# The second mixer's value projection as seven half-size products

## What was changed

The 512x1024 by 1024x1024 product for v is taken as a two by two block product in seven products of half size instead of eight (7 x 24 = 168 matmuls of 512 columns, before 192). Products 0 and 1 and 6 use the turned activations as they stand. Products 2 to 5 use four sums of quarters of the activations, which VectorE forms out of high and low parts, ScalarE rounds to a high part, and VectorE subtracts to a low part. Four sums of weight quarters are formed in DRAM by eight DMAs on GpSimd's queue. The weights are now 14 slabs of 12 matmuls each. Keys and queries of the first pair are multiplied between products 1 and 2, into banks 2 and 3. The parts of v are put together by copies of ScalarE and eight additions of VectorE. GpSimd keeps the low parts of the weight slabs.

```diff
+            v_op_high(0)                      # ScalarE
+            act.wait_ge(slab_done, v_slab_end(1))
+            v_copy("x", 0)
+            v_copy("x", 1)
+            v_op_high(1)
+            v_high(0, 1)
+            v_high(1, 2)
+            v_op_high(2)
             k_high(0)
-            split_hi(RPA_KQ + RING)
+            v_split(2, 3)
+            v_op_high(3)
             q_high(0)
-            split_hi(RPA_KQ + 1 + RING)
+            v_split(3, 5)
+            act.wait_ge(slab_done, v_slab_end(2))
+            v_copy("y", 4)
+            v_copy("y", 5)
+            v_split(5, 7)
...
             feed_forward(0, FFN_IN[0])        # GpSimd
+            for step in range(len(SUM_STEPS)):
+                v_block_sum(step)
             root(1, 0)
...
-            for n in range(RPA_V, RPA_KQ):
-                split_lo(n + RING)
+            for n in range(RPA_KQ0, RPA_V2 + 2):
+                split_lo(n)
...
             nc.gpsimd.memset(r_b[:, :, :, 0:2 * P], 0.0).then_inc(bias_zeroed, 1)
             pool.wait_ge(far_full, 16)
             bias_relative(0)
+            for n in range(RPA_V2 + 2, RPA_KQ + RING):
+                split_lo(n)
...
+            dve.wait_ge(turned_lo[1], 2 * TILES)          # VectorE
+            own(nc.vector.tensor_tensor(v1, a21_hi, a22_hi, ALU.subtract))
+            own(nc.vector.tensor_tensor(v1, v1, a21_lo, ALU.add))
+            nc.vector.tensor_tensor(v1, v1, a22_lo, ALU.subtract).then_inc(term_sum, 1)
+            dve.wait_ge(term_sum, R_TERMS + 1)
+            own(nc.vector.tensor_tensor(v2, v1, a11_hi, ALU.subtract))
+            nc.vector.tensor_tensor(v2, v2, a11_lo, ALU.subtract).then_inc(term_sum, 1)
+            dve.wait_ge(term_sum, R_TERMS + 2)
+            v_op_low(0)
+            own(nc.vector.tensor_tensor(v3, v2, a12_hi, ALU.add))
+            nc.vector.tensor_tensor(v3, v3, a12_lo, ALU.add).then_inc(term_sum, 1)
+            dve.wait_ge(term_sum, R_TERMS + 3)
+            dve.wait_ge(slab_done, v_slab_end(1))
+            dve.wait_ge(part_copied, R_PARTS + 2)
+            v_add(0, None, "z", ALU.add)
+            v_add(1, None, "z", ALU.add)
+            v_op_low(1)
+            own(nc.vector.tensor_tensor(v4, a11_hi, a21_hi, ALU.subtract))
+            own(nc.vector.tensor_tensor(v4, v4, a11_lo, ALU.add))
+            nc.vector.tensor_tensor(v4, v4, a21_lo, ALU.subtract).then_inc(term_sum, 1)
+            dve.wait_ge(term_sum, R_TERMS + 4)
+            v_low(0, 1)
+            v_low(1, 2)
+            v_op_low(2)
             k_low(0)
+            v_op_low(3)
             q_low(0)
...
-            token_major(2, RPA_V, lambda half, t: RPA_V_BANKS[4 * half + t], behind_ln=1)      # TensorE
+            pe.wait_ge(turned_lo[1], TILES)
+            v_multiply(0)
+            turn_normed(1, 2)
+            v_multiply(1)
             for piece in kq_pieces(0):
                 kq_piece(*piece)
+            for p in range(2, PRODUCTS):
+                if p < PRODUCTS - 1:
+                    pe.wait_ge(term_lo, R_TERMS + p - 1)
+                if 3 <= p <= 5:
+                    pe.wait_ge(part_copied, R_PARTS + 2 * (p - 2))
+                if p == PRODUCTS - 1:
+                    pe.wait_ge(k_lo_done, 1)
+                    pe.wait_ge(q_lo_done, 1)
+                v_multiply(p)
             pieces = [piece for p in range(1, RPA_PAIRS) for piece in kq_pieces(p)]
             for piece in pieces[:LEAD]:
                 kq_piece(*piece)
             done = LEAD
-            pe.wait_ge(v_lo_done, 2 * TILES)
+            pe.wait_ge(part_merged, R_PARTS + 2 * TILES)
```

More of the change, by code:

```diff
@@ L67 @@
 MORE_RAWS = 2
+TAIL = 4
 GLA_V = 0
@@ L83 @@
 RPA_V = FFN_OUT[0] + DOWN
-RPA_KQ = RPA_V + KD
+RPA_KQ0 = RPA_V + TAIL
+RPA_V2 = RPA_KQ0 + 2
+RPA_KQ = RPA_V2 + 2 * 5 - 2
 RPA_OUT = RPA_KQ + 2 * RPA_PAIRS
@@ L102, in early_of, with v_product @@
             return n - b
+    return None
+def v_product(n):
+    if RPA_V <= n < RPA_KQ0:
+        return (n - RPA_V) // 2
+    if RPA_V2 <= n < RPA_KQ + 2:
+        return (n - RPA_V2) // 2 + 2
     return None
@@ L293, in build_program @@
         t4_sum = sb_at("t4_sum", [P, KD // 2, SEQ // 2], F32, prod_at)
+        v_ops = [halves_at(f"v_op{i}", [P, KD // 2, SEQ // 2], region + hi * KB, region + lo * KB)
+                 for i, (hi, lo) in enumerate(((48, 52), (56, 60), (68, 72), (88, 92)))]
         EARLY_TOKS, LATE_TOKS = slice(0, SEQ // 2), slice(SEQ // 2, SEQ)
@@ L413, in build_program @@
         half_prod = [sem(f"half_prod{n}") for n in range(2)]
-        tok_done = {n: sem(f"tok_done{n}") for n in (0, 2)}
+        tok_done = {0: sem("tok_done0")}
         tok_out = [sem(f"tok_out{n}") for n in range(3)]
@@ L430, in build_program @@
         qk_scaled = sem("qk_scaled")
[L431 to L436, removed]
+        proj_blocks = sem("proj_blocks")
+        term_sum = sem("term_sum")
+        term_hi = sem("term_hi")
+        term_lo = sem("term_lo")
+        part_copied = sem("part_copied")
+        part_merged = sem("part_merged")
         zeroed = sem("zeroed")
@@ L509, in build_program, with kq_bank, kq_slab, v_slab_end @@
         V_HEADS = HALF // RPA_D
-        RPA_V_BANKS = [4, 5, 0, 1, 2, 3, 6, 7]
+        R_TERMS, R_PARTS, R_STEPS = 4, len(R_QUARTERS), len(SUM_STEPS)
+        V_BANKS = {"x": (4, 5), "y": (6, 7), "z": (0, 1), "w": (2, 3)}
+        KQ0_BANK = 2
+        def kq_bank(p, is_q):
+            return KQ0_BANK + is_q if p == 0 else is_q
+        def kq_slab(p, is_q):
+            return RPA_KQ0 + is_q if p == 0 else RPA_KQ + 2 * p + is_q
+        def v_slab_end(p):
+            return RPA_V + 2 * p + 2 if p < 2 else RPA_V2 + 2 * (p - 2) + 2
+        def v_quarter(quarter, part):
+            t, half = R_QUARTERS[quarter]
+            return r_v[:, t, V_HEADS * half:V_HEADS * (half + 1), part, :]
+        def v_total(quarter):
+            t, half = R_QUARTERS[quarter]
+            return v_sum[:, t, V_HEADS * half:V_HEADS * (half + 1), 1, :]
+        def v_bank(b, quarter):
+            return bank[V_BANKS[b][R_QUARTERS[quarter][0] % 2]][:, :].rearrange("p (h d) -> p h d", d=RPA_D)
         def blocks_of(n0, j):
@@ L604, in _ @@
                     if p in SUM_READY:
-                        sp.wait_ge(r_blocks, 16 * SUM_READY[p])
+                        sp.wait_ge(proj_blocks, 16 * SUM_READY[p])
                     array, which = SOURCES[p]
                     sp.dma_start(raw_pair(slot).rearrange("p a c -> p (a c)"), a["r_" + array][which]).then_inc(raw_full[slot], 16)
+                    continue
+                if v_product(n) is not None:
+                    p = v_product(n)
+                    if p in SUM_READY:
+                        sp.wait_ge(proj_blocks, 16 * R_STEPS + 16 * SUM_READY[p])
+                    array, which = SOURCES[p]
+                    sp.dma_start(raw_pair(slot).rearrange("p a c -> p (a c)"), a["v_" + array][which]).then_inc(raw_full[slot], 16)
                     continue
@@ L754, in down_projection @@
                 square(ln, 3)
+                split_hi(RPA_KQ0)
+                split_hi(RPA_KQ0 + 1)
                 turned_high(ln, 2, banks)
+                split_hi(RPA_V2)
+                split_hi(RPA_V2 + 1)
                 turned_high(ln, 3, banks)
@@ L914, in r_op_highs @@
                 for i in range(3):
-                    act.wait_ge(r_op_sum, i + 1)
-                    nc.scalar.activation(r_ops[i]["hi"][:, :, :], r_ops[i]["sum"][:, :, :], ACT.Copy).then_inc(r_op_hi, 1)
+                    act.wait_ge(term_sum, i + 1)
+                    nc.scalar.activation(r_ops[i]["hi"][:, :, :], r_ops[i]["sum"][:, :, :], ACT.Copy).then_inc(term_hi, 1)
             token_major(0, GLA_V, lambda half, t: 4 * half + t, lambda half, t, b: nc.scalar.activation(
@@ L997, in _ @@
             load_gb(0)
-            act.wait_ge(r_op_lo, 4)
+            act.wait_ge(term_lo, 4)
             r_copy("x", 6)
@@ L1098, in _, with v_op_high, v_copy, v_high @@
             load_bias(1)
-            token_major(2, RPA_V, lambda half, t: RPA_V_BANKS[4 * half + t], lambda half, t, b: nc.scalar.activation(
-                r_v[:, t, V_HEADS * half:V_HEADS * (half + 1), 0, :], b[:, :].rearrange("p (h d) -> p h d", d=RPA_D), ACT.Copy))
+            def v_op_high(i):
+                act.wait_ge(term_sum, R_TERMS + i + 1)
+                nc.scalar.activation(v_ops[i]["hi"][:, :, :], v_ops[i]["sum"][:, :, :], ACT.Copy).then_inc(term_hi, 1)
+            def v_copy(b, quarter):
+                nc.scalar.activation(v_total(quarter), v_bank(b, quarter), ACT.Copy).then_inc(part_copied, 1)
+            def v_high(quarter, merges):
+                act.wait_ge(part_merged, R_PARTS + merges)
+                nc.scalar.activation(v_quarter(quarter, 0), v_total(quarter), ACT.Copy).then_inc(tok_out[2], 1)
+            def v_split(first, end):
+                for slab in range(first, end):
+                    split_hi(RPA_V2 + slab)
+            v_op_high(0)
```

(133 more changed lines are left out.)

42 lines of the change are left out of this document (22 added, 20 removed).

## The computation

```python
def rpa_mixer(x, w_in, rel_bias, w_out):
    q, k, v = jnp.split(x @ w_in, 3, axis=-1)     # w_in: 1024 x 3072, so v = x @ (1024 x 1024)
    ...                                           # 16 heads of 64, softmax over the key band
    o = lax.map(one_chunk, jnp.arange(nc))
    return o @ w_out
```

## Where the time went without the edit

| what | value |
|---|---|
| median of three runs | 1125.68 us |
| the profiled execution | 1125.79 us |
| its span | 1124.0 us |
| TensorE (PE) busy | 1113.3 us, 99% |
| VectorE (DVE) busy | 867.2 us, 77% |
| ScalarE (ACT) busy | 582.8 us, 52% |
| GpSimd (POOL) busy | 360.6 us, 32% |
| share of PE in the chain that ended last | 97% |

### Its profile

How to read it: one execution, slowest core, us unless ns; L and a number is a source line. 1 busy time by engine, 2 the same in 40 slices (tenths; PEclk the granted TensorE clock), 3 DMA queues, 4 the chain that set the end, 5 groups by cost and what they waited for, 6 DMA issues and landing times.

```text
span 1124.0 us, 17952 instructions
## 1 busy us (share of the span) xinstructions
PE 1113.3 (99%) x6516; PEld 975.4 (87%) x6516; DVE 867.2 (77%) x1333; ACT 582.8 (52%) x948; POOL 360.6 (32%) x248
## 2 busy tenths in 40 slices
PE   9999999999999999999999999999999999999997
PEld 7888888989999998888887878778989999998886
DVE  6777673788999996997604676757879999979987
ACT  4455653345555555555525565762445555556553
POOL 1752325053333322000545443550423333330001
PEclk9999999999999999999999999999999999999999
DMA  6858724176898846664332212142159879817551
GB/s 228 248 158 237 272 78 151 62 245 182 251 295 207 241 125 259 207 208 147 107 113 75 95 47 95 48 150 76 38 208 281 222 249 283 215 75 299 197 187 75
DMA packets 38091, 194.87 MB, mean 173 GB/s; under 512 B 3329, under 2 KB 7553, under 8 KB 23953
## 3 DMA queue, kind: packets, MB, share of 16 engines
q1 hardware_dynamic: 19904, 125.41, 31.2%
q0 software_dynamic: 11648, 54.53, 19.1%
q10 hardware_dynamic: 6480, 14.17, 3.6%
HBM read 192.00 MB, written 59.77 MB: 224 GB/s over the span
## 4 chain that ended last, share of the span: by engine, by line
PE 97%; DVE 1%; issue 1%; ACT 0%; DVEq 0%; POOL 0%; POOLq 0%; ACTq 0%
PE bank L2230 26%; PE bank L2232 26%; PE bank L2231 26%; PE bank L2404 6%; PE bank L2402 3%; PE bank L2718 2%; PE bank L2702 2%; PE bank L2261 1%; PE bank L2313 1%; PE bank L2739 1%; PE bank L2738 1%; PE bank L2551 1%; DVE s_w_lo L1418 1%; PE bank L2544 0%; PE bank L2559 0%
## 5 line engine op out<-in xcount | busy, mean ns | idle before, releaser
L1249 POOL TENSOR_TENSOR s_w_lo<-s_raw,s_w_hi 128x1024 fp32r<-128x1024 f32 x54 | 140.6, 2623 | 143.9 <-ACT s_w_hi L656 143.8
L656 ACT ACTIVATE s_w_hi<-s_raw 128x1024 fp32r<-128x1024 f32 x113 | 117.7, 1057 | 99.2 <-PE bank L2232 80.8
L1286 POOL TENSOR_TENSOR s_w_lo<-s_raw,s_w_hi 128x512 fp32r<-128x512 f32 x36 | 67.0, 1862 | 237.0 <-ACT s_w_hi L788 237.0
L2230 PE MATMUL bank<-s_t_both,s_w_hi 128*128 128x512 f32 (+1 forms) x400 | 142.1, 355 | 0.0
L2231 PE MATMUL bank<-s_t_both,s_w_hi 128*128 128x512 f32 (+1 forms) x400 | 140.5, 351 | 0.0
L2232 PE MATMUL bank<-s_t_both,s_w_lo 128*128 128x512 f32 (+1 forms) x400 | 140.5, 351 | 0.0
L2404 PE MATMUL bank<-s_t_both,s_w_hi 128*128 128x512 f32 x288 | 105.0, 398 | 0.0
L1418 DVE TENSOR_TENSOR s_w_lo<-s_raw,s_w_hi 128x1024 fp32r<-128x1024 f32 x56 | 69.5, 1241 | 40.5 <-ACT s_w_hi L656 25.4
L2230 PE MATMUL bank<-s_w_hi,s_t_both 128*128 128x512 f32 x224 | 88.7, 396 | 0.0
L2232 PE MATMUL bank<-s_w_hi,s_t_both 128*128 128x512 f32 x224 | 87.3, 390 | 0.0
L2231 PE MATMUL bank<-s_w_lo,s_t_both 128*128 128x512 f32 x224 | 87.2, 389 | 0.0
(11 more groups left out here) (286 smaller groups left out, 3331.6 us busy)
## 6 DMA issues: line engine op xcount, KB each, us to landing
s_raw<-stream SPq DMA_DIRECT2D x71, 1024.0 KB, 4.8
sums<-down POOLq DMA_DIRECT2D x12, 2816.0 KB, 20.3
s_more_raw<-sums SPq DMA_DIRECT2D x12, 1024.0 KB, 5.0
sums<-sums POOLq DMA_DIRECT2D x4, 2816.0 KB, 13.3
s_raw<-down SPq DMA_DIRECT2D x8, 1024.0 KB, 5.9
r_sums<-r_down POOLq DMA_DIRECT2D x6, 1024.0 KB, 9.9
s_raw<-r_sums SPq DMA_DIRECT2D x4, 1024.0 KB, 5.0
s_ln_gb<-ln_gb ACTq DMA_DIRECT2D x4, 1024.0 KB, 8.6
```

The costliest lines, as they stand in the source:

```text
L656: nc.scalar.activation(w_parts(n, cols)[0], raw_pair(SLOTS[pair])[:, n % 2, cols], ACT.Copy).then_inc(hi_done, new)
L1249: nc.gpsimd.tensor_tensor(lo, raw_pair(SLOTS[place // 2])[:, n % 2, cols], hi.bitcast(F32), ALU.subtract).then_inc(lo_done, new)
L1286: nc.gpsimd.tensor_tensor(w_lo[:, up_at, HALF:], raw[:, slot, 1, HALF:], w_hi[:, up_at, HALF:].bitcast(F32), ALU.subtract).then_inc(lo_don ...
L2230: nc.tensor.matmul(out, l_hi, r_hi, start=start, stop=False, skip_group_check=skip)
```

## Forecast, written ahead of the run

TensorE was taken to bound the kernel where the change acts, busy without a gap through the value projection. Losses of 4, 4.5 and 3.5 us, 12 in all, less 5.4 saved gave about 6.5 us slower: 1132 us, range 1123.2 to 1136.

## Measured

Run time went up by 0.75%.

The changed kernel takes 1133.96 us (median of four, 1133.43 to 1135.46), against 1125.70 us for the kernel before on the same chip (four, 1125.51 to 1125.76). The ratio is 1.0075, 95% interval 1.0062 to 1.0088: 8.3 us slower. The profiled execution took 1134.17 us with a span of 1132.2 us.

The account below looks back on a forecast made before the run.

Parts of the forecast that it names:

- The saving of 5.4 us: Value projection on TensorE: a product of 24 matmuls takes 5.4 us, so dropping one of eight saves 5.4 us.
- That whole operations of VectorE and GpSimd exclude each other: Sums in the value projection: the engines do not run 128x1024 operations side by side; VectorE's steps grow from 1.2 us.
- The first operand 4 us late: VectorE's chain after the last turned tile: first operand ready at about 570 us, TensorE wants it at 566; 4 us lost.
- the alternation: VectorE's sums alternate with GpSimd's splits and bias work; five or six steps grow from 1.2 to 2.4 or 3.6 us.
- TensorE to wait 4.5 and 3.5 us for the two slabs of the third pair of weight slabs: High parts stand on ScalarE behind the first additions and the fourth sum: 4.5 us for the first slab, 3.5 the second.
- The strongest way to the other side: GpSimd's splits finish before the sums begin; only ScalarE's order costs 2.5 us: 1123 us. Faster by over 0.2%: chance 0.14.
- The sums in DRAM free: The DRAM sums of value weights run in GpSimd's idle time and should cost nothing.

Follow-up runs that it names:

- the execution of 1124.37 us: Profiled execution of the changed kernel with all fourteen GpSimd low parts of the stage over 8 columns, DRAM sums and ScalarE's order kept; median 1126.21 us, ratio 1.0002.
- the one with no stop: The changed kernel with all fourteen low parts over 8 columns and without the eight DMAs of the weight sums; 1120.10 us (1119.81 to 1120.25), ratio 0.9949.

## Looking back

### Why the prediction was right in time and wrong in part of its grounds

I forecast 1132 us, 5.4 us saved and 12 lost, all 12 in the value projection; it took 1133.96 us, 8.3 us more than before, with 5.4 us saved and nearly 14 lost. The main cause of the outcome is that VectorE's chain of sums of activation quarters (the operands of four of the seven products) and GpSimd's low parts of weight slabs exclude each other. When GpSimd's first four low parts of this stage, for which TensorE had never waited, covered 8 columns instead of 1024, VectorE's slowed operations fell from 3.0 to 3.5 us to 1.2 to 1.3, and the kernel took 1130.57 us, 3.4 us less. With all fourteen cut so it took 1126.21 us, 7.8 us less. (That also gives TensorE the ten later low parts 2.2 us sooner each, and how much that alone brings was not tried.) The second cause, which I had ruled out, is the traffic of the sums of weights in DRAM: without it the kernel took 1129.21 us, 4.75 us less. Without both it took 1120.10 us, 5.9 us less than the kernel before beside it.

**The saving of 5.4 us: right.** I counted 24 matmuls of 0.227 us. In the kernel without both causes the value projection, from GpSimd's first step of the normalisation ahead of it to VectorE's first operation on the scores, took 77.83 us where the kernel before has 83.28, 5.45 us less.

**That whole operations of VectorE and GpSimd exclude each other: right.** I read it from an operation on 12 elements that lasted 2.27 us, until GpSimd's ended. After the change the last normalisation took 3.47 us and the first two operations of the sums 3.00 and 3.30 us beside GpSimd's low parts; with four of these cut to 8 columns they took 1.28, 1.23 and 1.23 us. The Trainium skill, SBUF — State Buffer, section "SBUF: two separate sides", says that VectorE with two SBUF inputs and a GpSimd operation take a shared pair of ports by an exclusive lock for a whole instruction. By that rule an operation lasts its own time and what is left of GpSimd's 2.4 us, at most 3.6 to 3.7 us, and the traces agree. They also agree that an operation with one input in PSUM stays clear of it: two operations of 128x512 with such an input took 1.29 us together at 557.6 us, beside GpSimd's low parts, and 1.29 us with these over 8 columns.

**The first operand 4 us late: wrong.** I had it ready 16 us after the last turned tile, with five or six slowed operations, and TensorE coming to it 12 us after that tile. It was ready 11.8 us after the tile (558.9 to 570.7), and TensorE came to it at 570.84, just behind. What had made TensorE late until then, 3.7 us from the down projection and 1.1 us for the last tile, had put off the tile as well and gave the operand no time. GpSimd had finished its four low parts at 564.2, so only two operations waited long, and its bias work behind them cost the next two 0.2 us each (1.43 and 1.38 us). The step that failed is the alternation carried past the end of GpSimd's low parts.

**TensorE to wait 4.5 and 3.5 us for the two slabs of the third pair of weight slabs: the place right, the sizes not.** TensorE stood 4.0 us for the first slab, released by GpSimd's low part behind ScalarE's high part behind the first additions, and only 0.5 us for the second; 0.4 us for the slab after it were not forecast. Neither were the 2.5 us that twelve matmuls at the lower clock cost after the first stop: the granted clock was 0.70 from 580 to 590 us, after 4 us without a matmul. The Trainium skill, TensorE: Matmul & The Clock Gate, section "What's actually happening", tells that the clock of TensorE is gated to 1.2 GHz after idling and released to 2.4 by activity. The trace agrees.

**The strongest way to the other side: it did not come, and it left too much out.** I named the case that GpSimd's low parts are through before VectorE's sums begin, so that only the order on ScalarE costs some 2.5 us: 1123 us, which was itself just outside my range, from 1123.2. They were not through: they ended at 564.2 us, and the sums began at 558.9. The kernel with the first four of them short is that case. TensorE's stops in the stage were then 0.4 and 2.9 us, not far from the 2.5, but slower matmuls followed them, and the down projection's loss stood beside: 1130.57 us. The order on ScalarE moved alone gave nothing in time (1134.18 us): the single stop became stops of 1.2, 1.6 and 2.6 us, two of them on VectorE's low parts. In the profiled execution the stage was 1.8 us shorter and the untouched down projection 1.7 us longer. With the order moved, four low parts short and no sums in DRAM the kernel took 1125.09 us, with one stop of 2.8 us left, since the later low parts then met the second operand's low part and the fourth sum.

**The sums in DRAM free: wrong.** I had put them at nothing. I looked at GpSimd, which was idle, and not at the DMA engines, which were 75% busy with 285 GB/s in the same window. With the sums they were fully busy. A load of 1 MB into the second pair of raw buffers, the down projection's, took 8.2 us instead of 5.3 (medians, 434 to 521 us), TensorE stopped for 2.7 us, and some 1.6 us at the lower clock followed. With the sums left out the stop was gone and the load took 5.6 us. The Trainium skill, DMA: Bandwidth & Descriptors, section "Queues, rings and completion order", says that each DMA engine takes packets from its queues in turn. By that rule a second queue takes a share from the loads that TensorE waits for, and the trace agrees in the lengthened loads.

So the figure was near by luck: two errors went opposite ways. About 7.5 us were too many, 4 for the late operand and 3.5 for the two slabs. Left out were 4.3 us for the sums, 2.5 us for the clock, 1.1 us for the last tile and 0.4 us for a further slab. By the profiled execution 9.9 us were lost in the value projection, of which 1.4 us were not traced, and 4.3 us in the down projection; 0.6 us were won ahead of both.

### What to carry to other kernels

Before work is given to an idle engine, look at what it shares: GpSimd's idle time was real, but its low parts of 128x1024 cost VectorE's chain some 2 us wherever one met an operation with both inputs in SBUF, and its DMAs cost the loads of another stage. A stop of TensorE should be priced with the slower matmuls that can follow, here 2.5 us on top of 4.0. And when a stop has been explained, take away the cause and not the last link: the order on ScalarE was the last link, and its move gained under 2 us in the stage and nothing in the time, because the next stops lay close behind the first.

### What the runs showed of the hardware that I had not expected

- How many matmuls of half speed follow a stop of TensorE did not go by the length of the stop. Stops of 2.50 us (in the execution of 1124.37 us) and 2.61 us had none behind them, those of 2.7 to 2.9 us eight, one of 3.18 us fourteen, one of 3.74 us seven, one of 3.80 us twelve. The kernel with the stop of 2.50 us spread over 3.4 us in ten runs (1124.34 to 1127.76), the one with no stop over 0.4 us in four. That the clock makes this spread is not shown: none of the longer runs was profiled. The mean granted clock was 0.995 to 0.998 in the five longer runs and 0.996 to 0.999 in the five shorter, but the longest of all had 0.998.
- After the stop in the down projection the lower clock came about 1 us after the matmuls had begun again (449.6 against 448.5 us), not with the first of them.
- The second of the eight sums, issued at 439.5 us beside the down projection's first loads, kept GpSimd's queue waiting for 17.7 us, those behind it for 7.1 to 11.6 us. From 460 to 521 us the DMA engines were 95 and 98% busy with them and TensorE lost nothing (61.0 of 61 us busy): in this kernel full DMA engines cost TensorE time in the first 20 us of the down projection alone.
